# Where the seven-product SwiGLU starts: three old-form column pairs instead of two, wider steps for its token operands, and a later place for a ScalarE copy

**Profiler page.** The page is one execution under the profiler, slowest core; times in us unless marked ns, Lnnn a source line. Parts: engine busy times, 40 slices in busy tenths (PEclk is TensorE's granted clock), DMA queues, the critical chain, the costliest instruction groups (busy, mean ns, idle before and its releaser), DMA issues.

```text
span 3242.0 us, 49984 instructions
## 1 busy us (share of the span) xinstructions
PE 3047.6 (94%) x20410; PEld 2569.4 (79%) x20410; DVE 2089.7 (64%) x2970; ACT 1412.2 (44%) x2216; POOL 182.7 (6%) x169
## 2 busy tenths in 40 slices
PE   7999999999997999999988999979999999979998
PEld 5777856788877989877868989768898778768896
DVE  5467564434456657778666757766677876666676
ACT  4433253323334435365534435443444474443453
POOL 0012300000012000000021000020000000020000
PEclk9999999999998999999998999989999999989999
DMA  6100145323322233221323223322323212222332
GB/s 256 35 30 29 36 136 176 114 94 98 97 72 91 79 104 106 97 72 62 101 65 98 85 93 110 117 68 94 107 93 102 85 55 91 85 85 79 104 100 96
DMA packets 83651, 299.75 MB, mean 92 GB/s; under 512 B 9824, under 2 KB 11232, under 8 KB 81504
## 3 DMA queue, kind: packets, MB, share of 16 engines
q1 hardware_dynamic: 83424, 296.55, 27.5%
HBM read 290.23 MB, written 6.29 MB: 91 GB/s over the span
## 4 chain that ended last, share of the span: by engine, by line
PE 79%; DVE 8%; ACT 5%; issue 5%; POOL 3%; DMA 0%; ACTq 0%; DVEq 0%; SPq 0%; POOLq 0%
PE PS L2103 48%; PE PS L2122 19%; PE PS L2218 3%; ACT SPL L2533 1%; ACT SPL L2523 1%; PE PS L2468 1%; POOL HALF L3546 1%; DVE HALF L2895 1%; PE PS L2452 1%; PE PS L2423 1%; PE PS L2134 1%; DVE SPL L2883 1%; DVE SM L3257 1%; PE PS L2411 1%; DVE R L2967 1%
## 5 line engine op out<-in xcount | busy, mean ns | idle before, releaser
L2103 PE MATMUL PS<-HS,SPL 128*128 128x512 f32 x4296 | 1016.8, 395 | 15.8 <-DVE SPL L2883 7.3
L2103 PEld LDWEIGHTS PS<-HS,SPL 128*128 128x128 f32 x4296 | 799.4, 188 | 206.8 <-issue 24.1
L2122 PE MATMUL PS<-MIX,SPL 128*128 128x256 f32 x6048 | 749.6, 287 | 112.2 <-issue 55.0
L2122 PEld LDWEIGHTS PS<-MIX,SPL 128*128 128x128 f32 x6048 | 742.7, 196 | 121.4 <-issue 121.2
L2103 PE MATMUL PS<-FF,SPL 128*128 128x512 f32 x2880 | 655.6, 389 | 0.0
L2883 DVE TENSOR_TENSOR SPL<-RAW,SPL 128x1024 fp32r<-128x1024 f32 (+1 forms) x339 | 403.4, 1195 | 355.1 <-ACT SPL L2523 352.2
L2103 PEld LDWEIGHTS PS<-FF,SPL 128*128 128x128 f32 x2880 | 540.0, 188 | 111.3
L2523 ACT ACTIVATE SPL<-RAW 128x1024 fp32r<-128x1024 f32 (+1 forms) x339 | 347.5, 1031 | 479.0 <-PE PS L2103 452.9
L2887 DVE TENSOR_TENSOR SPL<-SUMS,SPL 128x1024 fp32r<-128x1024 f32 x128 | 156.4, 1222 | 59.3 <-ACT SPL L2533 59.3
L2533 ACT ACTIVATE SPL<-SUMS 128x1024 fp32r<-128x1024 f32 x128 | 135.2, 1056 | 129.2 <-PE PS L2103 70.1
L2887 DVE TENSOR_TENSOR SPL<-RAW,SPL 128x1024 fp32r<-128x1024 f32 (+1 forms) x144 | 137.6, 956 | 82.8 <-ACT SPL L2533 82.8
(11 more groups left out here) (343 smaller groups left out, 3112.0 us busy)
## 6 DMA issues: line engine op xcount, KB each, us to landing
RAW<-in_w_ff_in SPq DMA_DIRECT2D x176, 512.0 KB, 3.7
RAW<-in_w_in SPq DMA_DIRECT2D x88, 512.0 KB, 3.6
RAW<-in_w_ff_out SPq DMA_DIRECT2D x80, 512.0 KB, 3.8
RAW<-in_w_ff SPq DMA_DIRECT2D x64, 512.0 KB, 3.5
MW<-in_w_mod SPq DMA_DIRECT2D x32, 512.0 KB, 3.9
RAW<-in_w_out SPq DMA_DIRECT2D x24, 512.0 KB, 3.8
MW<-in_w_mod SPq DMA_DIRECT2D x8, 1024.0 KB, 19.3
RAW<-in_w_ple_gate SPq DMA_DIRECT2D x16, 512.0 KB, 3.7
```

The lines of the kernel that those rows point to most:

```text
L2103: m = pe.matmul(o, w[x][:, r.kp + k, rows], r.T[:, r.k0 + k, y, 0:r.cols], start=r.start and k == 0 and (x, y) == (0, 0), stop=r.stop and ...
L2122: m = pe.matmul(o, SPL[:, p.at, x, p.cols(r.half, c)], r.T(c, y), start=r.start and c == 0 and (x, y) == (0, 0), stop=c == 3 and (x, y) == ...
```

**Old kernel.**

- time, median of 3 runs: 3243.12 us (3242.96 to 3244.13)
- the profiled execution: 3243.74 us, span 3242.0 us
- PE busy: 3047.6 us (94%)
- DVE busy: 2089.7 us (64%)
- ACT busy: 1412.2 us (44%)
- POOL busy: 182.7 us (6%)
- PE idle just before matmuls of the seven-product form: 112.2 us
- granted clock, 984.5 to 1010 us: 0.79
- granted clock, 1010 to 1030 us: 1.00

**Task.**

```python
def rmsnorm(x, g):
    xf = x.astype(jnp.float32)
    y = xf * lax.rsqrt(jnp.mean(xf * xf, axis=-1, keepdims=True) + EPS)
    return (y * g.astype(jnp.float32)).astype(x.dtype)

def swiglu(x, w_in, w_out):
    a, b = jnp.split(x @ w_in, 2, axis=-1)
    return (jax.nn.silu(a) * b) @ w_out
...
    for i in range(DEPTH_2):
        h = h + FFN_RES * swiglu(rmsnorm(h, g_ff1[i]), w_ff1_in[i], w_ff1_out[i])
        h = h + hybrid_mixer(rmsnorm(h, g_mix[i]), ...)
        h = h + FFN_RES * swiglu(rmsnorm(h, g_ff2[i]), w_ff2_in[i], w_ff2_out[i])
        gate = jax.nn.sigmoid(rmsnorm(h, g_ple[i]) @ w_ple_gate[i])
        h = h + gate * (p[i] @ w_ple_proj[i])
```

**Patch.** Pair 2 is made in the old form too, so 16 instead of 18 halves per SwiGLU are in the seven-product form. The chunks are placed four passes apart instead of two; the low parts of chunk c come in the same pass as the scaling of chunk c+1, ahead of it. The weight sums of the second seven-product half go from GpSimd to VectorE and from `HALF` to `SUMS`. ScalarE's high parts of the gated output (`quarters_b`) are placed after the first `keep` of the following seven-product half instead of at the end of their own half; at the end of a group of pairs they keep their place.

```diff
-            later.append([5 + 2 * c, mix])
-            later.append([8 + 2 * c, lambda: emit("mix_in", r, "DVE")])
+            later.append([5 + 4 * c, mix])
+            later.append([9 + 4 * c, lambda: emit("mix_in", r, "DVE")])
...
-        F.T = SUMS[at][n % 2] if n >= 2 else HALF[n].rearrange("p (a b) n -> p a (b n)", a=4)
+        F.T = SUMS[at][n % 2] if n else HALF[0].rearrange("p (a b) n -> p a (b n)", a=4)
...
-        F.sums_after = [built[2 + n]] if n < 2 else [first] if n < 4 else []
-        if n < 2:
+        F.sums_after = [built[2]] if n == 0 else [first] if n < 3 else []
+        if n == 0:
             emit("weights_mix", F, "POOL")
...
         keep(0, m, F.X, G and G.Y.rel)
+        if last_lows:
+            emit("quarters_b", last_lows[0], "ACT")
         prod(A, 1, F.Y, four(1), True, [])
...
-                        emit("quarters_b", F)
+                        emit("quarters_b", F, "DVE")
                         last_lows.append(F)
 
-                if j >= 2:
+                if j >= 3:
                     fast(W[w1][l, j], at, len(history), history, built, first, evict_a)
...
             if last_lows:
+                emit("quarters_b", last_lows[0], "ACT")
                 emit("quarters_lo", last_lows.pop())
...
-                if p.mixed and p is p.F.units[0] and p.F.n >= 2:
+                if p.mixed and p is p.F.units[0] and p.F.n:
                     STEPS.append(("weights_mix", p.F, "DVE"))
...
-            if F.n >= 4:
+            if F.n >= 3:
```

**Outcome.** The kernel now needs 1.3% less time.

| | before | after |
|---|---|---|
| time, median (range) | 3243.04 us (3242.23 to 3244.13, 4 runs) | 3201.96 us (3200.22 to 3204.51, 4 runs) |
| ratio, 95% interval | | 0.9874 [0.9857, 0.9891] |
| span of the profiled execution | 3242.0 us | 3201.6 us |
| PE busy | 3047.6 us | 3047.1 us |
| PE not busy | 194.4 us | 154.5 us |

A forecast was written before the change was run, and what follows sets the result against it. TensorE was taken to bound these stages, except at the start of the seven-product form. Stall and slow clock near 0 net, about 18 us of kept-copy waits gone: 3243 - 18 = 3225 us, range 3195 to 3245.

The forecast's parts named there:

- Waits for the kept copy: At pair seams, ScalarE's later copy should remove 24 waits of 0.85 us: about 18 us beyond those already counted.
- nearly all: Idle ahead of seven-product matmuls: four SwiGLU starts, 73 us, plus 33.6 us of kept-copy waits nearly make the 112.2 us.
- The start: Start of the seven-product form: last low parts 21 us later, paying for the removed halves; near 0 net per SwiGLU.
- removed matmuls: Third old-form pair: takes 20.0 us or a little more from TensorE plus a 0.9 us wait, and gives 21.9 us.
- Stall and slow clock: At the seven-product form's start: both stay about as they were, in smaller parts, near 0 net per SwiGLU.
- The chain of VectorE, GpSimd and ScalarE: Work ahead of the seven-product form's start: puts the last low parts near 1007 us, 21 us later than before.
- The stated way to the slower side: Chain before the start 6 us longer per SwiGLU; 24 us eat the 18, giving 3250 us; slower had chance 0.10.

**Why the prediction was right on the direction and missed the size.**

The forecast was 3225 us, 18 us less; the time was 3202 us, 41 us less. It lies in the range, but the gain was more than twice the one forecast.

**The main cause of the gain is the later ScalarE copy.** Put alone into the kernel before, it took the time from 3242.4 to 3215.0 us (27.4 us); taken out of the changed kernel, it cost 26 us (3228.2 against 3202.0). The cause is ScalarE's order at a seam, where TensorE goes from one seven-product column pair to the next. There ScalarE waited 1.95 us for VectorE's gated product, ahead of the kept copy (its copy of a partial product out of the bank, which the next product needs), and TensorE sat 0.96 us at each of 24 seams. In the changed kernel no such wait is left.

Where the 40.5 us lie, summed over the four SwiGLUs from start to start of TensorE's stretches in the two profiled executions:

| stretch | before | after | gain | forecast gain |
|---|---|---|---|---|
| column pairs 0 to 3, the start of the seven-product form in them | 417.8 us | 407.7 us | 10.1 us | 0 |
| second products (`FF`) behind the first two groups of pairs | 354.6 us | 348.4 us | 6.2 us | 0 |
| pairs 4 to 10, with 20 of the seams | 588.7 us | 564.4 us | 24.3 us | 18 us |

**Waits for the kept copy: mechanism right, size short by 6 us.** The prediction split the 33.6 us of these waits into 13 us for the four first ones, behind the start of the form, and 0.85 us for each of 24 seams, and counted 18 us of gain beyond the seam of the removed pair (20 times 0.85 is in fact 17). The 13 us came from taking the first SwiGLU's 3.31 us four times; the four were 3.31, 2.30, 2.30 and 2.64 us, 10.6 in all, which leaves 0.96 for a seam. And a seam costs more than its idle time: 168 matmuls took 21.35 us from start to start with one and 20.16 us without, so 1.19 us, and 20 seams make 24 us.

**Waits for a bank of the second product: left out, 6 us.** The prediction accounted for "nearly all" of the 112.2 us of idle time. What it left out is this line of the trace of before, for the same matmuls:

```profile
  DVE XT L3288: 5.3, 6
```

At the start of a group's first product TensorE waited 0.88 us, six times, until VectorE had read a result of the second product. These waits are gone in all four kernels with three old-form pairs that were measured, and stand unchanged (5.2 and 5.3 us) in the two others with two. From start to start they are worth 1.03 us each. Banks are handed out in turn and the removed pair draws fewer of them, so the likely reason is that the first product now falls on another bank; no run shows that by itself, and nobody planned it.

**The start: net zero was forecast; 10 us came.** This is the step that failed. The prediction said that a third old-form pair would give TensorE about as much work as it took away, that the last token operands would come 21 us later, and "Stall and slow clock thus stay about as they were". Its rows put the removed matmuls at 20.8 us, not 20.0, which is 3 us in all. That the wider steps would not take away the stall was right: in the first SwiGLU TensorE sat 18.34 and 1.31 us before, and 16.11, 3.28 and 1.19 after. The chain of VectorE, GpSimd and ScalarE was put at 1007 us for the last low parts; they were done at 1004.3, and TensorE started at 1008.93, held by something else. That 1007 lies near the start is luck. Two things did not stay:

- A pause of 3.31 us behind the first 24 matmuls, for the kept copy. After the change TensorE starts only when VectorE has read a bank of the last old-form half (from 1008.10 us, for 0.68), and by then those evictions, which had delayed the kept copy, are nearly through. The wait for the bank mostly hides the old one: with the banks turned by four TensorE started 4.5 us earlier, stopped again for 1.21 us, and was only 2.5 us ahead after the two halves.
- With the pause a second stretch of low clock went. The windows of before (us, PE busy and matmuls, granted clock, then DMA share and GB/s):

```profile
985.50:987.00 1.50, 1.42 (x6) 0.50 0.00 0
...
988.50:990.00 1.50, 1.47 (x12) 1.00 0.00 0
990.00:993.20 3.20, 0.00 (x0) 0.80 0.00 0
993.20:995.00 1.80, 1.73 (x8) 0.50 0.10 14
995.00:997.00 2.00, 2.00 (x11) 0.50 0.82 246
...
999.00:1000.00 1.00, 1.00 (x11) 1.00 0.00 0
```

and of after, where the clock comes back once and stays:

```profile
1008.90:1010.00 1.10, 1.07 (x5) 0.50 0.00 0
...
1012.00:1013.00 1.00, 1.00 (x7) 0.53 0.68 78
1013.00:1014.00 1.00, 1.00 (x10) 1.00 0.69 217
1014.00:1015.00 1.00, 1.00 (x11) 1.00 1.01 410
```

The balance in the first SwiGLU: the start came 23.0 us later (1008.93 - 985.58, less 0.4 us by which that trace was late already). The first two halves then took 22.15 us instead of 27.6 (30.47 us for 192 matmuls, less 24 at 0.12), which gives 5.4 back: 3.3 of pause, 2.1 of low clock. Two halves with a seam, 21.35 us, were gone. 23.0 - 5.4 - 21.35 is -3.8 us. In the other three the start came 23.2 us later and 3.8 to 4.2 us came back, so they gained 1.9, 2.1 and 2.3 us; together 10.1.

**What each part of the change was worth**, by runs that built it up: the copy alone took 27.4 us; the moved sums alone 6.8 us (3235.6 us), since VectorE's evictions no longer ran beside GpSimd; copy, sums and third pair with the old narrow steps reached 3184.8 us, which leaves 23.4 us for the third pair if the parts add (it was not measured alone; the 6.2 us of bank waits are among them); and the wider steps gave 17.2 us back, from 3184.8 to 3202.0. The last is measured. The wider steps put four more weight splits, and the evictions between them, into the line ahead of the last chunk: with narrow steps the same three pairs started the form 3.9 to 4.6 us earlier in each SwiGLU.

**The stated way to the slower side**, a chain 6 us longer in each SwiGLU through the added evictions and weight sums, did not happen: the form started 23.0 to 23.2 us later, 2 more than the 21 forecast. The moved sums lie behind the start of the form, not in front of it, and moving them alone made the kernel faster.

**What to carry to other kernels.**

On an engine that works in order, a copy that nobody waits for yet must not stand ahead of one that the bottleneck engine needs, above all when it has a wait of its own: moving it past the needed one was worth 27 us of 3243 here at no cost. Forecast a seam by start-to-start distances of the same matmuls with and without it, since the idle column left out 0.23 of its 1.19 us. Account for every line of the idle time that a change can touch: the 5.3 us left out here were worth 6. When a stall ends, follow the next wait behind it before calling its length a gain: of 4.5 us won at one bank, 2.5 were left after two halves.

**What the runs showed of the hardware.**

- The granted clock fell a second time after a short pause. In the first SwiGLU of before it had come back to 1.00 at 988.5 us, was 0.80 over a pause of 3.31 us and 0.50 (1.2 GHz of 2.4) through 993.2 to 998 us, while TensorE was busy. The changed kernel, without that pause, had one such stretch there, 1008.9 to 1013 us. A pause did not always bring it: the kernel before with only the copy moved sat 2.2 us at the same place and was granted 1.00 from 993.7 us on; there the first low stretch had lasted until 991.5. The Trainium skill, page "TensorE: Matmul & The Clock Gate", section "What's actually happening", states that the clock has these two levels and is set by how busy TensorE has been recently; by that rule, the trace agrees: levels of 0.50 and 1.00, and the low one when TensorE restarts after 16 to 18 us of idle.
- VectorE and GpSimd slowed each other on SBUF operands. GpSimd's first subtraction of a chunk took 1.65 us beside VectorE's low parts and 0.74 us alone, and the three low-part subtractions 3.24 us instead of 2.16; VectorE's product of two SBUF operands took 1.05 us beside GpSimd's weight sums and 0.69 us alone. The Trainium skill, page "SBUF — State Buffer", section "Who interferes with whom", states that a VectorE instruction with two SBUF inputs contends with a GpSimd instruction that reads SBUF; the traces agree. It did not decide the schedule: with the chunks two passes apart, where the two overlap, the changed kernel was 17 us faster than with four, where these subtractions don't.
- A wait of 2.02 us for a bank ahead of old-form matmuls on `FF` was followed by granted clock 0.50 in one of the windows behind it (1258 to 1260 us of the changed kernel with its banks turned by four); all `FF` matmuls of that run were busy 660.7 us, against 655.6 in the others.
